# A two-layer, two-stage transformer on one core: the PSUM banks and the order of the score matmuls in the first attentions

### What is the reference?

```python
def diff_attention(q1, q2, k1, k2, v, lam):
    ...
    def one_block(args):
        qb1, qb2, bi = args
        ...
        def probs(q, k):
            s = jnp.einsum('bhqd,bhkd->bhqk', q, k).astype(jnp.float32) * scale
            return jax.nn.softmax(jnp.where(mask, s, NEG_INF), axis=-1)

        att = probs(qb1, k1) - lam * probs(qb2, k2)
        return jnp.einsum('bhqk,bhkd->bhqd', att.astype(v.dtype), v)
...
        merged = (g_a * (y_a @ w_pool_out[i])
                  + g_b * (y_b @ w_conv_out[i])
                  + g_c * (y_c @ w_attn_out[i]))
        h = h + merged @ w_o[i]
```

### What does the change do?

Only TensorE's program changes. The scores of blocks 0 and 1 are both made ahead of `cb`; after that every odd step i makes the scores of blocks i+1 and i+2, and even steps make none. Scores of block i use banks 0 and 1 (even i) or 2 and 3 (odd i). The transposes, the sums of squares of the heads and the `fill` groups share banks 4 to 6, where they had 0 to 6; `cb` uses 4 to 7.

```diff
                 for x in range(2):
                     key = ("sc", l, i, x)
-                    take(key, ("p_exp", (l, i, x)), of=range(7))
+                    take(key, ("p_exp", (l, i, x)), of=(2 * (i % 2) + x,))
...
             def turn(i):
...
-                take(key, ("p_t", (l, i)), of=range(7))
+                take(key, ("p_t", (l, i)), of=range(4, 7))
...
             def out_sum(h):
                 key = ("oms", l, h)
-                take(key, ("o_ms", (l, h)), of=range(7))
+                take(key, ("o_ms", (l, h)), of=range(4, 7))
...
             def fill(f, head=None):
...
-                    take(key, ("g_t", (l, br, 2 * j + m)), of=range(7))
+                    take(key, ("g_t", (l, br, 2 * j + m)), of=range(4, 7))
...
-                    take(key, ("bo_v", (l, br, 2 * j + m)), of=range(7))
+                    take(key, ("bo_v", (l, br, 2 * j + m)), of=range(4, 7))
...
             scores(0)
+            scores(1)
             for j in range(2):
                 ks = (2 * j, 2 * j + 1)
-                from_x(("cb", l, j), [("cb", l, k) for k in ks], [[("part_w", ("yb", l, k))] for k in ks], n)
+                from_x(("cb", l, j), [("cb", l, k) for k in ks], [[("part_w", ("yb", l, k))] for k in ks], n, of=range(4, 8))
             for i in range(16):
-                if i < 15:
-                    scores(i + 1)
+                if i % 2:
+                    for b in (i + 1, i + 2):
+                        if b < 16:
+                            scores(b)
                 if i in FILL_AT:
                     fill(FILL_AT[i], i // 4 - 1 if i % 4 == 1 and i > 4 else None)
                 if 0 < i < 15:
```

### What did one profiled run look like?

The page is one execution under the profiler, slowest core; times in us unless marked ns, Lnnn a source line. Parts: engine busy times, 40 slices in busy tenths (PEclk is TensorE's granted clock), DMA queues, the critical chain, the costliest instruction groups (busy, mean ns, idle before and its releaser), DMA issues.

```text
span 3194.5 us, 36420 instructions
## 1 busy us (share of the span) xinstructions
PE 3143.1 (98%) x14951; PEld 2552.7 (80%) x14951; DVE 1981.9 (62%) x2667; ACT 1224.9 (38%) x1644; POOL 593.3 (19%) x461
## 2 busy tenths in 40 slices
PE   9999999999999999999999999999999999999998
PEld 6877788888887788888888866787888888888886
DVE  6555657566666556677655567756555589963433
ACT  4234442233432344322244355644333353342222
POOL 1000000000100010699961010002333001010000
PEclk9999999999999999999999999999999999999999
DMA  3222233454222223355432000023332422222221
GB/s 125 83 93 80 86 145 135 168 195 181 88 90 89 80 93 107 143 187 190 178 106 93 26 30 28 14 80 132 116 129 106 151 94 91 106 84 101 93 105 66
DMA packets 55621, 342.40 MB, mean 107 GB/s; under 512 B 5984, under 2 KB 7840, under 8 KB 18208
## 3 DMA queue, kind: packets, MB, share of 16 engines
q1 hardware_dynamic: 54080, 337.46, 29.5%
q10 hardware_dynamic: 1376, 2.62, 0.2%
HBM read 327.47 MB, written 12.58 MB: 106 GB/s over the span
## 4 chain that ended last, share of the span: by engine, by line
PE 85%; DVE 10%; ACT 3%; issue 1%; DMA 0%; DVEq 0%; POOL 0%; ACTq 0%; POOLq 0%
PE PS L264 84%; DVE wl L273 1%; DVE FA L281 1%; DVE UL L273 1%; ACT PB L270 1%; PE PS L267 1%; DVE PB L273 1%; DVE SC L273 1%; ACT UH L270 1%; DVE PS L273 1%; DVE SC L281 1%; ACT SC L270 1%; DVE ST L293 0%; ACT FA L270 0%; DVE FA L273 0%
## 5 line engine op out<-in xcount | busy, mean ns | idle before, releaser
L264 PE MATMUL PS<-UH,wh 128*128 128x512 f32 (+1 forms) x2104 | 832.8, 396 | 9.8 <-DVE UL L281 6.0
L264 PE MATMUL PS<-UH,wl 128*128 128x512 f32 (+1 forms) x2104 | 818.9, 389 | 0.0
L264 PE MATMUL PS<-UL,wh 128*128 128x512 f32 (+1 forms) x2104 | 818.3, 389 | 0.0
L273 DVE TENSOR_TENSOR wl<-raw,wh 128x2048 fp32r<-128x2048 f32 (+2 forms) x255 | 561.1, 2202 | 391.1 <-ACT wh L270 391.0
L264 PE MATMUL PS<-RH,wh 128*128 128x512 f32 (+2 forms) x1640 | 645.3, 393 | 1.7 <-DVE RL L281 0.9
L264 PE MATMUL PS<-RH,wl 128*128 128x512 f32 (+2 forms) x1640 | 639.5, 390 | 0.0
L264 PE MATMUL PS<-RL,wh 128*128 128x512 f32 (+2 forms) x1640 | 639.2, 390 | 0.0
L270 ACT ACTIVATE wh<-raw 128x2048 fp32r<-128x2048 f32 (+2 forms) x255 | 452.5, 1780 | 237.0 <-DMA raw<-in_wall 174.7
L264 PEld LDWEIGHTS PS<-UH,wh 128*128 128x128 f32 x2104 | 397.1, 189 | 116.1 <-issue 23.9
L264 PEld LDWEIGHTS PS<-UL,wh 128*128 128x128 f32 x2104 | 397.4, 189 | 82.6 <-issue 3.8
L264 PEld LDWEIGHTS PS<-UH,wl 128*128 128x128 f32 x2104 | 396.9, 189 | 82.6
(11 more groups left out here) (215 smaller groups left out, 3165.6 us busy)
## 6 DMA issues: line engine op xcount, KB each, us to landing
raw<-in_wall SPq DMA_DIRECT2D x224, 1024.0 KB, 4.8
FA<-in_wmod SPq DMA_DIRECT2D x48, 1024.0 KB, 4.9
raw<-in_wall SPq DMA_DIRECT2D x29, 512.0 KB, 3.5
kspec<-FA SPq DMA_DIRECT2D x8, 1024.0 KB, 6.9
FA<-kspec SPq DMA_DIRECT2D x8, 1024.0 KB, 6.9
PB<-in_window SPq DMA_DIRECT2D x16, 256.0 KB, 5.0
Hs<-in_xT ACTq DMA_DIRECT2D x4, 512.0 KB, 8.1
FA<-in_w SPq DMA_DIRECT2D x4, 512.0 KB, 5.7
```

The costliest lines, as they stand in the source:

```text
L264: return self.put(self.eng and self.eng.matmul(out, w, x, start=start, stop=stop, skip_group_check=True))
L273: return self.put(self.eng and self.eng.tensor_tensor(out, a, b, op))
```

### How long did it take before?

| | before |
|---|---|
| time of the profiled execution | 3196.26 us |
| its span | 3194.5 us |
| PE busy | 3143.1 us (98%) |
| PE weight load busy | 2552.7 us (80%) |
| DVE busy | 1981.9 us (62%) |
| ACT busy | 1224.9 us (38%) |
| POOL busy | 593.3 us (19%) |
| PE's share of the chain that ended last | 85% (DVE 10%, ACT 3%) |

### Faster or slower?

New time over old: 1.0087, so slower.

The changed kernel takes 3223.17 us, median of 4 runs from 3221.40 to 3225.36; the kernel before took 3196.41 us beside it (4 runs). The ratio is 1.0087, with a 95% interval of 1.0075 to 1.0099: 26.8 us slower, about twice the 12.4 us that were forecast.

The account below looks back on a forecast made before the run. TensorE was taken to bound the attention. Per layer, waits of 3.5 and 3.4 plus 1.9 less 2.0 us, times two layers, gave 13.6 us, shaded to 12.5: 3208.8 us, range 3202 to 3214.

Parts of the forecast that it names:

- The first wait: Ahead of cb, scores of blocks 0 and 1 wait for VectorE to empty the pw banks: 3.5 us per layer.
- The second wait: In step 1, block 3's scores wait for banks 2 and 3, freed by block 1's exponentials: 3.4 us per layer.
- any new wait of its own is added whole: In the attention TensorE is busy 179.89 of 180 us, so each new wait of its own adds its full length.
- The third point: Steps 4, 8 and 12: scores no longer cover ScalarE's 0.60 us copy of the transposed block; 1.9 us per layer lost.
- The gain from making scores in pairs: Scores made back to back save an estimated 0.25 us for each of 8 merges, 2 us per layer.
- banks 4 to 6 suffice for the fills: In the attention's fill groups, three banks are enough; no cost was put on them.

### Why was the prediction too low by half?

The main cause of the outcome: the new banks and the new order make TensorE, which was busy for all but 0.11 us from 160 to 340 us, wait in two places per layer, ahead of the convolution branch's groups (cb) and in step 1 of the pipeline, and each wait brings a stretch at half clock. With the first wait alone taken away the kernel took 3210.57 us, with the second alone 3210.20, with both 3198.66, against 3223.17 changed and 3196.41 before.

**The first wait was forecast rightly, at 3.5 us per layer.** Counting the `take` calls, the forecast had the four pw groups, which VectorE scales out of PSUM, in banks 1, 0, 2, 3, so the first scores had to wait until VectorE emptied them. With the gap filled by spare matmuls, so that the clock stayed up, cb began 4.28 us later than before; less the 0.63 of block 1's scores that left their old place, that is 3.65.

**The second wait was forecast rightly, at 3.4 us per layer.** Block 3's scores need the banks of block 1, whose exponentials hang on cb's last group. TensorE idled 2.73 us. With that gap filled too, so that the clock stayed up, the fill of step 1 began 5.72 us after the transposes of step 0 instead of 1.11; less the 1.06 of block 3's own scores, which moved there, that is 3.55.

**The step that failed: "any new wait of its own is added whole".** It priced a wait of TensorE at its length, and here each cost more. The granted clock, 1.00 through this stretch before, fell to 0.50 in layer 0 within the second of three gaps of 1.05, 1.00 and 0.24 us and stayed there up to 173.3 us, and again just behind the gap of 2.73 us, up to 204 us. Levels of 1.00 and 0.50 are 2.4 and 1.2 GHz. The Trainium skill's page "TensorE: Matmul & The Clock Gate", Part 1 (the HAM clock gate), names these same two levels, and says that it is activity that releases the lower one; the trace agrees, 1.00 while the engine worked, 0.50 after it stood, and 1.00 again behind work without a gap. The size, from the starts of the same work in the changed kernel and in the one with filled waits: in layer 0 cb starts 0.5 us later at the first place and takes 1.9 us more up to the transposes of step 0; at the second place the fill starts 0.9 us later against those transposes and takes 2.0 us more. That is 2.4 and 2.9, 5.3 us in all. In layer 1 the first place costs 1.6 and the second 2.7, 4.3 us. Measured as a time it was 10.3 us in both layers: with spare matmuls in the gaps, and nothing else changed, the kernel took 3212.84 us. This term was missing from the sum.

**The third point, ScalarE's copy of the transposed block that no scores cover any more in steps 4, 8 and 12, was right in size and is small.** TensorE idles 0.69 us in each of these steps; 0.63 us of scores that had covered it are paid elsewhere, 1.9 us per layer, as forecast.

**The gain from making scores in pairs was about right.** Two blocks of 128 and 256 columns made together take 0.85 us where they took 0.42 and 0.63 apart, and 384 and 512 take 1.70 instead of 0.85 and 1.06: a pair saves 0.21 us. An even step with a fill also spares one change from 128 to 64 rows and back. From its transposes to the second matmul of the fill it was 1.70 us with 1.06 of scores, and is 0.45: 0.19 saved. The Trainium skill's page "TensorEngine Tiling (Array Packing)", Key Properties, states that a change of tiling mode drains the engine; the 0.19 us fit that, though no run isolates the change. For eight pairs, half of them with such an even step, that would be 8 x 0.21 + 4 x 0.19 = 2.4 us per layer. The two waits split the pairs of blocks 0 and 1 and of blocks 2 and 3, so the changed kernel gains 6 x 0.21 + 4 x 0.19 = 2.0 us, where 2.0 were forecast.

**What else was missed is small.** Three waits per layer of 0.5 to 0.6 us: twice TensorE reaches the branch projection of a step without scores before VectorE has made the low halves of its weights (start of the group 0.65 us after the last matmul instead of 0.23, and a slower restart), and once block 11's scores wait for block 9's exponentials (2.28 instead of 1.70 us for that pair). Against the kernel before, they are most of the 2.4 us that were left, at 3198.66 us, when both large waits were gone. With the old order put back on the new banks the kernel took 3196.63 us against 3195.88 for the kernel before, so these waits come from the order. That banks 4 to 6 suffice for the fills was right.

The whole, from one kernel's time to the next: 10.3 us go when the waits are filled (3223.17 to 3212.84), the slow clock; 14.2 more when they are taken away (to 3198.66), the waits themselves; and 2.4 us are left over the kernel before, the order's rest. These are differences of a chain of runs and add up of themselves; apart from them, the traces of layer 0 give 2 x (3.65 + 3.55) = 14.4 us for the waits, and those of both layers 5.3 + 4.3 = 9.6 us for the clock. Forecast were 13.8 for the waits, nothing for the clock and about -0.2 for the rest, and the 13.6 was then shaded down to 12.5, for which no row spoke. "Slower" was right and its chance of 0.84 rested on the right mechanism; the range of 3202 to 3214 had no room for the clock.

### What carries over to other kernels?

Where TensorE is never idle, price a new wait like these as its length plus a stretch at half clock: here about 2.3 us of gaps close together brought 1.6 to 2.4 us more, and one gap of 2.73 us brought 2.7 to 2.9, so the bill was about 1.7 times the wait (14.2 us of waits, 24.5 in all). Single gaps of 0.69 us brought nothing more. If a wait cannot be avoided, move real work into it, and failing that spare matmuls: 42 of them in this kernel, 21 per layer, gave back 10.3 us. Before a buffer's rotation is replaced by fixed places, write down who held each place last at the first use; here both costly waits stood at the start of the pipeline, where `of=range(4, 8)` on the groups ahead and one block's scores a step later took back 24.5 of 26.8 us.

### What did the runs show of the hardware that was not expected?

One gap of 2.73 us was enough to bring the granted clock from 1.00 to 0.50. In layer 0 it fell only when the engine worked again: the microsecond from 196 to 197 us, with the last of the gap in it, reads 1.00, the next 0.63. It then stayed at 0.50 for about 7 us of solid work, up to 204 us. The same gap had the same effect with the first wait taken away, when the engine had worked without a gap and at 1.00 from 164 us to it.

At the first place, after 104 us at 1.00 and without a gap (60 to 164 us), no single gap was over 1.05 us, and the same program did not fare the same in both layers. In layer 0 the clock fell within the second gap and was low for about 7 us. In layer 1 the gaps were 1.05, 1.00 and 0.76 us; the clock held until behind the third and was back after some 3 us, and there the slow stretch cost 1.6 us instead of 2.4:

```profile
1029.00:1030.00 1.00, 0.32 (x1) 0.29 (x2) 1.00 (x2) 0.34 (x1) 0.00 (x0) 1.00 1.02 426
1030.00:1031.00 1.00, 1.00 (x3) 0.50 (x2) 0.90 (x2) 0.98 (x2) 0.00 (x0) 0.56 1.07 451
1033.00:1034.00 1.00, 1.00 (x4) 0.78 (x4) 0.00 (x0) 1.00 (x1) 0.00 (x0) 0.73 0.00 0
```

What sets the moment of the fall and the length of the slow stretch, these runs do not show. Single gaps of 0.69 us with work around them, in steps 4, 8 and 12, had no such effect: the granted clock from 240 to 280 us and on to 320 us was 1.00.

```profile
240.00:280.00 40.00, 39.31 (x183) 31.52 (x183) 19.59 (x32) 15.27 (x23) 0.00 (x0) 1.00 0.23 79
280.00:320.00 40.00, 39.05 (x185) 30.91 (x184) 24.22 (x55) 16.45 (x30) 5.52 (x4) 1.00 0.21 79
```

In the profile slow clock looks like work, not like waiting: the busy time of PE rose by 11.5 us with the same number of instructions. The page's row of PEclk digits shows nothing of it (9 in every slice, as before), since a slice is 80 us long; windows of 4 us do.
